# The second block's MLP: three quarters of the down products by seven products in 512-feature blocks

## The chip, the cores and the metric

One core of a Trainium2 chip runs the whole program. The metric is the device time of an execution in microseconds. TensorE (PE) multiplies, VectorE (DVE), ScalarE (ACT) and GpSimd (POOL) work beside it, and SyncE (SP) issues the weight stream's transfers.

## The reference

The program is a hybrid decoder of two layers ("first block") and a two-layer diffusion transformer on its result ("second block"). Only the MLP of the second block's layers changes:

```python
def sq_relu_mlp(h, w1, w2):
    return jnp.square(jax.nn.relu(h @ w1)) @ w2
...
        x = x + g2 * sq_relu_mlp(h, w_mlp1[l], w_mlp2[l])
        if need_ctx:
            ...
            xc = xc + g2c * sq_relu_mlp(hc, w_mlp1[l], w_mlp2[l])
```

The model width is 1024 and the hidden width 4096. Layer 0 has 768 tokens (256 of a context, 512 of the sequence), and layer 1 only the 512, since the context is not needed after it. Everything is float32.

## The kernel before

Activations lie with the feature on the partition and the token along the row. A float32 product is made of three matmuls: every operand is split into a rounded upper part (`hi`) and a remainder (`lo`), and `hi x hi`, `hi x lo` and `lo x hi` are added up in PSUM. For the weights ACT makes `w_hi` from the loaded `w_raw` (`split`, L1505), and POOL subtracts to get `w_lo` (`lower`, L589), four operations of 256 columns a chunk.

Weights come as one stream of chunks of 128 x 1024 numbers, in the order in which PE uses them. `w_raw` has two slots: SP loads the next chunk into a slot when `lo_ready` tells that POOL is done with the one before. `w_hi` and `w_lo` have four slots (`RING`): ACT splits chunk n+4 when `chunk_used` tells that PE has used chunk n. All queues run in the order of the code, and a wait holds up what stands behind it.

The second block's MLP runs in quarters of 1024 hidden features: eight up chunks (`normed`, matmuls at L1028 to L1030), each making 128 hidden features for all tokens from `c_hi`, `c_lo`; then eight down chunks (`hidden_chunk`, the same lines), each making 128 output features from the quarter's eight hidden tiles in `u2_hi`, `u2_lo`. In layer 0 a weight tile is used for 512 columns and then again for 256 (the context); in layer 1 for 512. The first three up chunks of a layer are worked together, while the norm ahead of them is still arriving (`first_normed`); the last quarter's down products are `hidden_last`, where the next norm begins.

After an up chunk ACT takes the positive part into `sq_2` (L2085 context, L2086 sequence), splits the next weights, and makes `u2_hi` (L2089); DVE squares (L2977) and makes `u2_lo` (L2970). After a down chunk DVE adds the scaled PSUM bank to the streams `cx` and `x` (L2910, L2912), once a quarter for each output tile. PSUM has eight banks of 512 numbers; `bank_read` tells PE that a bank is free. The waits are semaphores, and the order is written out by hand.

## Time and profile before

| | us |
|---|---|
| Median of 3 runs | 3364.2 |
| Lowest and highest run | 3360.8, 3364.57 |
| The profiled execution, first to last instruction (span) | 3361.6 |
| PE busy in it | 3318.0 |
| POOL, DVE, ACT busy in it | 1799.5, 1644.2, 1223.8 |

The span is that of one profiled execution and ends with the last instruction; the median lies 2.6 us above it. Busy time is the union of an engine's instructions, and PE's weight loads (PEld) run beside its matmuls. In a timeline a matmul's record reaches past the start of the next one, so the distance of two starts is what one costs. A release ("<-") names what ended an engine's idle time. Layer 0's MLP lies at about 2081 to 2630 us of the span, layer 1's at about 2992 to 3355.

### The profile page before, as it was taken

What the parts mean: (1) busy time and instruction counts of PE and PEld (TensorE: products, weight loads), DVE (VectorE), ACT (ScalarE), POOL (GpSimd) and SP (SyncE); (2) the same over time, 40 slices, a digit from 0 to 9 for tenths busy, and PEclk for the clock granted to TensorE, in tenths of its full rate; (3) what the DMA queues carried; (4) which work ended last, traced back from release to release, by engine and by line L of the source; (5) the groups of instructions that cost most, each with busy time, mean ns of one, the idle gap of its engine ahead of it and who ended that gap; (6) DMA issues with size and microseconds to landing.
All of it is one profiled execution on the core that took longest, in us unless ns stands there. A gap on an engine that the chain in (4) does not pass through costs nothing.

```text
span 3361.6 us, 49896 instructions
## 1 busy us (share of the span) xinstructions
PE 3318.0 (99%) x17394; PEld 2747.4 (82%) x17394; DVE 1644.2 (49%) x2565; ACT 1223.8 (36%) x1991; POOL 1799.5 (54%) x2004
## 2 busy tenths in 40 slices
PE   8999999999999999999999999999999999999999
PEld 6778888888767888888888878888888788788887
DVE  4543257788544238778856445211212664442113
ACT  4433342224434233323434553221212435543223
POOL 5325568887434558888465223433434464246555
PEclk9999999999999999999999999999999999999999
DMA  5213345454322335555353112222211442133333
GB/s 173 82 51 95 99 139 180 168 179 135 112 66 66 97 96 192 169 176 176 108 135 92 50 54 91 70 63 63 62 63 63 120 126 76 57 113 107 96 98 107
DMA packets 106428, 358.56 MB, mean 107 GB/s; under 512 B 12000, under 2 KB 22496, under 8 KB 104352
## 3 DMA queue, kind: packets, MB, share of 16 engines
q1 hardware_dynamic: 71712, 257.13, 24.1%
q10 hardware_dynamic: 34560, 99.30, 9.2%
q8 instruction: 103, 1.69, 0.2%
q14 instruction: 53, 0.43, 0.0%
HBM read 336.79 MB, written 8.59 MB: 103 GB/s over the span
## 4 chain that ended last, share of the span: by engine, by line
PE 92%; issue 4%; DVE 2%; POOL 1%; ACT 1%; DMA 0%; ACTq 0%; POOLq 0%; DVEq 0%
PE ps L1028 9%; PE ps L1029 9%; PE ps L1030 9%; PE ps L683 8%; PE ps L685 8%; PE ps L684 8%; PE ps L937 3%; PE ps L939 3%; PE ps L938 3%; PE ps L1136 3%; PE ps L1137 3%; PE ps L1138 3%; PE ps L707 2%; PE ps L708 2%; PE ps L709 2%
## 5 line engine op out<-in xcount | busy, mean ns | idle before, releaser
L589 POOL TENSOR_TENSOR w_lo<-w_raw,w_hi 128x256 fp32r<-128x256 f32 x1904 | 1692.0, 921 | 1518.9 <-ACT w_hi L1505 1505.2
L1505 ACT ACTIVATE w_hi<-w_raw 128x1024 fp32r<-128x1024 f32 x472 | 498.7, 1057 | 730.6 <-PE ps L1030 328.8
L683 PE MATMUL ps<-h_hi,w_hi 128*128 128x512 f32 x944 | 373.3, 395 | 0.0
L685 PE MATMUL ps<-h_hi,w_lo 128*128 128x512 f32 x944 | 368.6, 391 | 0.0
L684 PE MATMUL ps<-h_lo,w_hi 128*128 128x512 f32 x944 | 368.6, 390 | 0.0
L2371 DVE SCALAR_TENSOR_TENSOR ada_junk<-ada_w,c_silu 128x1024 f32<-128x1024 f32 x192 | 320.2, 1668 | 3.3
L1136 PE MATMUL ps<-c_hi,w_hi 128*128 128x512 f32 (+1 forms) x832 | 298.4, 359 | 5.6 <-DVE vm L2630 3.2
L1137 PE MATMUL ps<-c_lo,w_hi 128*128 128x512 f32 (+1 forms) x832 | 285.9, 344 | 0.0
L1138 PE MATMUL ps<-c_hi,w_lo 128*128 128x512 f32 (+1 forms) x832 | 285.7, 343 | 0.0
L1028 PE MATMUL ps<-c_hi,w_hi 128*128 128x512 f32 (+1 forms) x792 | 279.1, 352 | 3.1 <-DVE c_lo L2542 3.1
L1029 PE MATMUL ps<-c_lo,w_hi 128*128 128x512 f32 (+1 forms) x792 | 278.3, 351 | 0.0
L1030 PE MATMUL ps<-c_hi,w_lo 128*128 128x512 f32 (+1 forms) x792 | 276.5, 349 | 0.0
L1029 PE MATMUL ps<-u_lo,w_hi 128*128 128x512 f32 (+1 forms) x784 | 276.2, 352 | 0.0
L1028 PE MATMUL ps<-u_hi,w_hi 128*128 128x512 f32 (+1 forms) x784 | 276.1, 352 | 0.0
L1030 PE MATMUL ps<-u_hi,w_lo 128*128 128x512 f32 (+1 forms) x784 | 274.3, 350 | 0.0
L2977 DVE TENSOR_TENSOR hf<-sq 128x768 f32<-128x768 f32 (+1 forms) x64 | 55.0, 859 | 320.4 <-ACT sq L2086 319.9
L684 PEld LDWEIGHTS ps<-h_lo,w_hi 128*128 128x128 f32 x944 | 178.2, 189 | 39.4 <-issue 2.4
L683 PEld LDWEIGHTS ps<-h_hi,w_hi 128*128 128x128 f32 x944 | 178.2, 189 | 38.8 <-issue 2.4
L685 PEld LDWEIGHTS ps<-h_hi,w_lo 128*128 128x128 f32 x944 | 177.9, 188 | 37.3
L937 PE MATMUL ps<-u_hi,w_hi 128*128 128x512 f32 x512 | 199.4, 389 | 0.0
L939 PE MATMUL ps<-u_hi,w_lo 128*128 128x512 f32 x512 | 199.2, 389 | 0.0
L938 PE MATMUL ps<-u_lo,w_hi 128*128 128x512 f32 x512 | 199.2, 389 | 0.0
(384 smaller groups left out, 6141.3 us busy)
## 6 DMA issues: line engine op xcount, KB each, us to landing
w_raw<-in_w SPq DMA_DIRECT2D x476, 512.0 KB, 3.6
ada_w<-in_ada ACTq DMA_DIRECT2D x96, 512.0 KB, 3.6
zs<-stage ACTq DMA_DIRECT2D x52, 128.0 KB, 2.1
m_row<-m_spill ACTq DMA_DIRECT2D x16, 384.0 KB, 5.4
wq_row<-wq_spill ACTq DMA_DIRECT2D x16, 384.0 KB, 5.4
x_spill<-x ACTq DMA_DIRECT2D x2, 2048.0 KB, 6.9
zs_m<-zm ACTq DMA_DIRECT2D x32, 128.0 KB, 2.1
bias<-in_rpb ACTq DMA_DIRECT2D x8, 512.0 KB, 3.5
```

The lines of the kernel that those rows point to most:

```text
L589: last = nc.gpsimd.tensor_tensor(w_lo[:, j, c], w_raw[:, j % RAW, c], w_hi[:, j, c].bitcast(F), ALU.subtract)
L683: nc.tensor.matmul(bank, w_hi[:, j, w], rhs_hi[:, k, :], start=(k == 0), stop=False)
L684: nc.tensor.matmul(bank, w_hi[:, j, w], rhs_lo[:, k, :], start=False, stop=False)
L685: last = nc.tensor.matmul(bank, w_lo[:, j, w], rhs_hi[:, k, :], start=False, stop=(k == n - 1))
L1028: nc.tensor.matmul(bank, w_hi[:, j, w], hi[:, part], start=(k == 0), stop=False)
L1029: nc.tensor.matmul(bank, w_hi[:, j, w], lo[:, part], start=False, stop=False)
L1030: return nc.tensor.matmul(bank, w_lo[:, j, w], hi[:, part], start=False, stop=(k == KT - 1))
L1136: nc.tensor.matmul(bank, w_hi[:, j, w], c_hi[:, k, part], start=(k == 0), stop=False)
L1137: nc.tensor.matmul(bank, w_hi[:, j, w], c_lo[:, k, part], start=False, stop=False)
L1138: return nc.tensor.matmul(bank, w_lo[:, j, w], c_hi[:, k, part], start=False, stop=(k == KT - 1))
L1505: nc.scalar.activation(w_hi[:, j, :], w_raw[:, j % RAW, :], ACT.Copy).then_inc(hi_ready, 1)
L2371: nc.vector.scalar_tensor_tensor(ada_junk[:, :], ada_w[:, s, :], 0.5, c_silu[:, v, :], ALU.mult, ALU.mult, accum_out=mod_3[:, v, s:s + 1]) ...
```

## The change

For three of the four quarters of both layers the down products are made by a scheme of seven products (Strassen in Winograd's form) in place of eight. A block is 512 hidden features (four tiles) by two output tiles (a "pair") by all tokens. The weight part of a pair, 2 x 2 quads of 256 columns, and the hidden part, 2 x 2 quarters by tile and by half of the tokens, are combined by additions; seven products of the combinations follow, and their sums give the four results. There are six blocks a layer, each with four pairs.

- The stream's order: an up chunk ahead, then for each block four up chunks (the fourth is the next block's first) and four pair chunks, each of two output tiles by 512 features. The number of chunks and of bytes stays. The last quarter stays as it was, with its first up chunk made ahead.
- PE: for each pair seven products of 2 x 3 matmuls, of half the tokens (384 columns in layer 0, 256 in layer 1), on three banks. Products 0, 5, 1 and 6 run on into one bank, 4 and 3 into another, 2 into a third. Before each further product on a bank PE waits until DVE has read it (`seventh_read`). The first two products of a block wait for the remainders of the hidden sums (`tokens_lo`).
- DVE: four sums of 256 columns for each pair's weights (`part_sums_of`, which waits for `parts_free`); for each two hidden tiles four sums of half the tokens and two remainders of four and three of them (`token_sums_of`); and seven additions from PSUM to the streams for each pair (`sevens_onto`), in place of one for each output tile and quarter. The additions to the first half of the tokens are two instructions in layer 0 (context, sequence).
- ACT: `s_hi`, 768 columns for each pair, ahead of `w_hi`; and the upper parts of the token sums, in place of `u2_hi`.
- POOL: `s_lo`, three more operations of 256 columns for each pair, ahead of the four of `w_lo`; its loop over the stream is cut around the blocks.
- The neighborhood attention shares semaphores with the first block's attention (`ns_ready` becomes `sc_ready`, and so on, with other counts), to free some for the new ones.

```diff
+SEVENS = (0, 1)
+BLOCK_FF, HALF_BLOCKS = 4, D_FF // 512 - 2
+QUAD = 2 * P
...
+    def mlp_by_sevens(up, down):
+        tile(up, 0)
+        for b in range(HALF_BLOCKS):
+            for t in range(1, BLOCK_FF + 1):
+                tile(up, (b * BLOCK_FF + t) * P)
+            rows = [np.concatenate([np.arange(t * P, (t + 1) * P) for t in (b * BLOCK_FF + e, b * BLOCK_FF + e + 2)]) for e in range(2)]
+            for m in range(0, KT, 2):
+                put(*[block(down, rows[e], np.arange(t * P, (t + 1) * P)) for t in (m, m + 1) for e in range(2)])
...
+            def lower_parts(g, j, pair):
+                pool.wait_ge(parts_hi, pair + 1)
+                for a in range(0, 3 * QUAD, LOWER):
+                    c = slice(a, a + LOWER)
+                    last = nc.gpsimd.tensor_tensor(s_lo[j][:, c], s_raw[:, c], s_hi[j][:, c].bitcast(F), ALU.subtract)
+                last.then_inc(parts_free, 1)
+                lower(g, j)
...
+                    for m in range(BLOCK_FF):
+                        lower_parts(*down_at(g + b * 2, m), pair_of(L, b, m))
+                    for j in range(1, RING):
+                        lower(g + b * 2 + 2, j)
+                    lower(g + b * 2 + 3, 0)
...
+            def seventh(bank, j, main, part, quad, wide, fresh, sums):
+                hi, lo = (w_hi[:, j, :], w_lo[:, j, :]) if main else (s_hi[j], s_lo[j])
+                for e in range(2):
+                    if sums:
+                        pe.wait_ge(tokens_lo, sums[e])
+                    w = slice(part * QUAD + e * P, part * QUAD + (e + 1) * P)
+                    t_h, t_l = t_hi[:, e, quad, 0:wide], t_lo[:, e, quad, 0:wide]
+                    nc.tensor.matmul(ps[:, bank, 0:wide], hi[:, w], t_h, start=(fresh and e == 0), stop=False, skip_group_check=True)
+                    nc.tensor.matmul(ps[:, bank, 0:wide], hi[:, w], t_l, start=False, stop=False, skip_group_check=True)
+                    last = nc.tensor.matmul(ps[:, bank, 0:wide], lo[:, w], t_h, start=False, stop=(e == 1), skip_group_check=True)
+                return last
+            def down_by_sevens(L, b, g, need_ctx):
+                wide = wide_half(need_ctx)
+                normed(g + 1, 0, need_ctx)
+                for m in range(BLOCK_FF):
+                    at, j = down_at(g, m)
+                    done = pair_of(L, b, m) * 6
+                    sums = [sums_of(L, b, e) * 2 for e in range(2)]
+                    run, second, third = SEVEN_BANKS[m % 2]
+                    arrive(at, j)
+                    if m < 2:
+                        pe.wait_ge(bank_read[m + 2], g + 3)
+                    else:
+                        pe.wait_ge(bank_read[m - 1], g + 4)
+                        pe.wait_ge(seventh_read, pair_of(L, b, m - 1) * 6)
+                    seventh(run, j, True, 0, 0, wide, True, None if m else [n + 1 for n in sums]).then_inc(seventh_ready, 1)
+                    seventh(third, j, True, 2, 4, wide, True, None if m else [n + 2 for n in sums]).then_inc(seventh_ready, 1)
+                    pe.wait_ge(seventh_read, done + 1)
+                    seventh(run, j, False, 1, 5, wide, False, None).then_inc(seventh_ready, 1)
+                    pe.wait_ge(seventh_read, done + 2)
+                    seventh(third, j, False, 2, 3, wide, False, None).then_inc(seventh_ready, 1)
+                    pe.wait_ge(seventh_read, done + 3)
+                    seventh(run, j, False, 0, 1, wide, False, None).then_inc(seventh_ready, 1)
+                    seventh(second, j, True, 1, 2, wide, True, None).then_inc(seventh_ready, 1)
+                    pe.wait_ge(seventh_read, done + 5)
+                    seventh(run, j, True, 3, 6, wide, False, None).then_inc(chunk_used, 1)
...
+            def mlp_by_sevens(L, g, need_ctx):
+                down_by_sevens(L, 0, g, need_ctx)
+                with pe.Fori(1, HALF_BLOCKS) as b:
+                    up_after_sevens(L, b, g + b * 2, need_ctx)
+                    down_by_sevens(L, b, g + b * 2, need_ctx)
...
+                def split_parts(g, j, pair):
+                    act.wait_ge(chunk_used, g * RING + (j + 1))
+                    act.wait_ge(part_sums, pair * 4 + 4)
+                    nc.scalar.activation(s_hi[j][:, :], s_raw[:, :], ACT.Copy).then_inc(parts_hi, 1)
+                    nc.scalar.activation(w_hi[:, j, :], w_raw[:, j % RAW, :], ACT.Copy).then_inc(hi_ready, 1)
+                def tokens_upper(L, b, e):
+                    n, wide = sums_of(L, b, e), wide_half(need_ctx)
+                    act.wait_ge(token_sums, n * 4 + 2)
+                    nc.scalar.activation(t_hi[:, e, 0:4, 0:wide], hid[:, 0:4 * wide].rearrange("p (q t) -> p q t", q=4), ACT.Copy).then_inc(tokens_hi, 1)
+                    act.wait_ge(token_sums, n * 4 + 4)
+                    nc.scalar.activation(t_hi[:, e, 4:7, 0:wide], t_sum[:, :, 0:wide], ACT.Copy).then_inc(tokens_hi, 1)
+                def positive(g, j):
+                    at = j % 2 * 2 * wide_half(need_ctx)
+                    act.wait_ge(chunk_used, g * RING + (j + 1))
+                    if need_ctx:
+                        nc.scalar.activation(hid[:, at:at + CTX], ps[:, 4 + j, 0:CTX], ACT.Relu)
+                    nc.scalar.activation(hid[:, at + ALL - SEQ - lo:at + ALL - lo], ps[:, j, :], ACT.Relu).then_inc(bank_read[j], 1)
+                def block_of_sevens(L, b, g):
+                    for j in range(1, RING):
+                        if j == 2:
+                            act.wait_ge(tokens_lo, sums_of(L, b, 1) * 2)
+                        positive(g, j)
+                        split_parts(g, j, pair_of(L, b, j - 1))
+                        if j % 2:
+                            tokens_upper(L, b, j // 2)
+                    act.wait_ge(tokens_lo, sums_of(L, b, 2) * 2)
+                    positive(g + 1, 0)
+                    split_parts(g + 1, 0, pair_of(L, b, RING - 1))
+                    for m in range(BLOCK_FF):
+                        split(*down_at(g, m))
...
+                def part_sums_of(g, j, pair):
+                    a11, a12, a21, a22 = [w_raw[:, j % RAW, a * QUAD:(a + 1) * QUAD] for a in range(4)]
+                    s3, s2, s4 = [s_raw[:, a * QUAD:(a + 1) * QUAD] for a in range(3)]
+                    dve.wait_ge(raw_ready[j % RAW], g * 32 + 16 * (j // RAW + 1))
+                    if not isinstance(pair, int) or pair:
+                        dve.wait_ge(parts_free, pair)
+                    nc.vector.tensor_tensor(s3, a11, a21, ALU.subtract).then_inc(part_sums, 1)
+                    nc.vector.tensor_tensor(a21, a21, a22, ALU.add).then_inc(part_sums, 1)
+                    dve.wait_ge(part_sums, pair * 4 + 1)
+                    nc.vector.tensor_tensor(s2, a22, s3, ALU.subtract).then_inc(part_sums, 1)
+                    dve.wait_ge(part_sums, pair * 4 + 3)
+                    nc.vector.tensor_tensor(s4, a12, s2, ALU.subtract).then_inc(part_sums, 1)
...
+                def token_sums_of(b, e):
+                    n, done = sums_of(L, b, e), squares_before(L) + 2 * e
+                    b11, b12, b21, b22 = [hid[:, a * wide:(a + 1) * wide] for a in range(4)]
+                    t1, t2, t4 = [t_sum[:, a, 0:wide] for a in range(3)]
+                    dve.wait_ge(v2_ready, b * BLOCK_FF + (done + 1))
+                    nc.vector.tensor_tensor(t1, b12, b11, ALU.subtract).then_inc(token_sums, 1)
+                    dve.wait_ge(v2_ready, b * BLOCK_FF + (done + 2))
+                    nc.vector.tensor_tensor(b12, b22, b12, ALU.subtract).then_inc(token_sums, 1)
+                    dve.wait_ge(token_sums, n * 4 + 1)
+                    nc.vector.tensor_tensor(t2, b22, t1, ALU.subtract).then_inc(token_sums, 1)
+                    dve.wait_ge(token_sums, n * 4 + 3)
+                    nc.vector.tensor_tensor(t4, b21, t2, ALU.subtract).then_inc(token_sums, 1)
+                    dve.wait_ge(tokens_hi, n * 2 + 1)
+                    nc.vector.tensor_tensor(t_lo[:, e, 0:4, 0:wide], hid[:, 0:4 * wide].rearrange("p (q t) -> p q t", q=4),
+                                            t_hi[:, e, 0:4, 0:wide].bitcast(F), ALU.subtract).then_inc(tokens_lo, 1)
+                    dve.wait_ge(tokens_hi, n * 2 + 2)
+                    nc.vector.tensor_tensor(t_lo[:, e, 4:7, 0:wide], t_sum[:, :, 0:wide], t_hi[:, e, 4:7, 0:wide].bitcast(F),
+                                            ALU.subtract).then_inc(tokens_lo, 1)
...
+                def sevens_onto(b, g, m):
+                    at, j = down_at(g, m)
+                    done = pair_of(L, b, m) * 6
+                    run, second, third = SEVEN_BANKS[m % 2]
+                    dve.wait_ge(seventh_ready, done + 1)
+                    onto_first(2 * m, run).then_inc(seventh_read, 1)
+                    dve.wait_ge(seventh_ready, done + 2)
+                    onto_second(2 * m + 1, third).then_inc(seventh_read, 1)
+                    dve.wait_ge(seventh_ready, done + 3)
+                    onto_second(2 * m, run).then_inc(seventh_read, 1)
+                    dve.wait_ge(seventh_ready, done + 4)
+                    dve.wait_ge(seventh_read, done + 3)
+                    onto_second(2 * m, third).then_inc(seventh_read, 1)
+                    dve.wait_ge(seventh_ready, done + 5)
+                    onto_second(2 * m + 1, run).then_inc(seventh_read, 1)
+                    if m == 0:
+                        squared(g + 1, 0)
+                    dve.wait_ge(seventh_ready, done + 6)
+                    onto_first(2 * m, second).then_inc(seventh_read, 1)
+                    dve.wait_ge(chunk_used, at * RING + (j + 1))
+                    onto_first(2 * m + 1, run).then_inc(bank_read[j], 1)
+                def block_of_sevens(b, g):
+                    for j in range(1, RING):
+                        part_sums_of(*down_at(g, j - 1), pair_of(L, b, j - 1))
+                        squared(g, j)
+                        if j % 2:
+                            token_sums_of(b, j // 2)
+                    part_sums_of(*down_at(g, RING - 1), pair_of(L, b, RING - 1))
+                    for m in range(BLOCK_FF):
+                        sevens_onto(b, g, m)
```

`down_at` gives the group and slot of a pair's chunk, `pair_of` and `sums_of` the running counts, `wide_half` half of the tokens; `up_after_sevens` waits for the banks of the pair before and calls `normed`; `squared` is DVE's square in place; `onto_first` and `onto_second` add a bank to the first and second half of the tokens. `SEVEN_BANKS` takes two sets of banks in turn.

## Rows read from the trace of the kernel before

**Rows 1.** The page: span, busy time of each engine, the weight stream's loads (KB each, us).

```profile
span 3361.6 us, 49896 instructions
...
PE 3318.0 (99%) x17394; PEld 2747.4 (82%) x17394; DVE 1644.2 (49%) x2565; ACT 1223.8 (36%) x1991; POOL 1799.5 (54%) x2004
...
w_raw<-in_w SPq DMA_DIRECT2D x476, 512.0 KB, 3.6
```

**Rows 2.** Windows in the MLPs: us, PE, PEld, DVE, ACT, POOL busy, PEclk, DMA, GB/s.

```profile
2150.84:2218.03 67.19, 67.19 (x386) 58.79 (x385) 10.96 (x17) 10.09 (x11) 24.03 (x32) 1.00 0.21 64
2218.03:2285.23 67.20, 67.20 (x386) 58.80 (x385) 13.35 (x15) 19.72 (x29) 26.78 (x32) 1.00 0.20 62
...
3088.80:3132.32 43.52, 43.52 (x193) 36.04 (x192) 9.40 (x14) 15.77 (x22) 23.83 (x32) 1.00 0.31 96
```

**Rows 3.** Timeline of PE: start us, duration us, engine, line, names.

```profile
2087.60 0.28 PE L1029 MATMUL ps<-c_lo,w_hi 128*128 128x256 f32 x1
...
2092.38 0.28 PE L1030 MATMUL ps<-c_hi,w_lo 128*128 128x256 f32 x1
```

**Rows 4.** Lines by form, window 2040:2640: busy us, mean ns, idle before.

```profile
L2554 DVE TENSOR_TENSOR squares<-squares,squares 128x256 f32<-128x256 f32 x2 | 0.8, 416 | 0.0
...
L2977 DVE TENSOR_TENSOR hf<-sq 128x768 f32<-128x768 f32 x32 | 31.3, 977 | 198.3 <-ACT sq L2086 198.3
...
L2910 DVE SCALAR_TENSOR_TENSOR cx<-ps,mod,cx 128x256 f32 x24 | 11.6, 484 | 165.8 <-PE ps L1030 165.8
...
L2089 ACT ACTIVATE u_hi<-hf 128x768 f32 x32 | 27.1, 846 | 5.7 <-DVE hf L2977 5.7
...
L2086 ACT ACTIVATE sq<-ps 128x512 f32<-128x512 f32 x32 | 18.9, 592 | 0.0
```

**Rows 5.** Timeline of DVE and POOL: first block's MLP; the last row second block's.

```profile
597.75 12.81 POOL L589 TENSOR_TENSOR w_lo<-w_raw,w_hi 128x256 fp32r<-128x256 f32 x10
...
606.42 0.69 DVE L2410 TENSOR_TENSOR tmp<-ps,rb_now 128x512 f32<-128x512 f32 x1
...
654.90 1.76 DVE L2371 SCALAR_TENSOR_TENSOR ada_junk<-ada_w,c_silu 128x1024 f32<-128x1024 f32 x1
655.54 1.72 POOL L589 TENSOR_TENSOR w_lo<-w_raw,w_hi 128x256 fp32r<-128x256 f32 x1
...
659.13 1.06 DVE L2399 TENSOR_TENSOR tmp<-stage 128x512 f32<-128x512 f32 x1 [0.78 <-ACT stage L1694]
660.11 0.68 DVE L2385 TENSOR_TENSOR u_lo<-tmp,u_hi 128x512 f32 x1
660.12 1.26 POOL L589 TENSOR_TENSOR w_lo<-w_raw,w_hi 128x256 fp32r<-128x256 f32 x1 [0.48 <-ACT w_hi L1505]
...
2202.57 2.81 POOL L589 TENSOR_TENSOR w_lo<-w_raw,w_hi 128x256 fp32r<-128x256 f32 x4 [5.47 <-ACT w_hi L1505]
```

**Rows 6.** One tile's instructions, hf_c: duration ns min/median/max.

```profile
L2542 DVE SCALAR_TENSOR_TENSOR c_lo<-hf_c,mod,c_hi x24: 472/480/1037, 2075.6 to 2999.4; 128x256 fp32r<-128x256 f32 x24
```

**Rows 7.** Timeline of ACT and DVE after an up chunk, layer 1.

```profile
3105.32 0.60 ACT L2086 ACTIVATE sq<-ps 128x512 f32<-128x512 f32 x1 [3.33 <-PE ps L1030]
...
3105.95 0.69 DVE L2977 TENSOR_TENSOR hf<-sq 128x512 f32<-128x512 f32 x1 [4.15 <-ACT sq L2086]
```

**Rows 8.** Timeline of DVE and PE where PE waits for c_lo.

```profile
2993.43 1.04 DVE L2542 SCALAR_TENSOR_TENSOR c_lo<-hf_c,mod,c_hi 128x256 fp32r<-128x256 f32 x1
...
2994.52 0.39 PE L1028 MATMUL ps<-c_hi,w_hi 128*128 128x256 f32 x1 [1.08 <-DVE c_lo L2542]
2994.75 0.28 PE L1029 MATMUL ps<-c_lo,w_hi 128*128 128x256 f32 x1
```

**Rows 9.** Windows where PE starves and after: as rows 2.

```profile
1990.70:1993.10 2.40, 0.04 (x1) 0.04 (x1) 1.14 (x4) 2.40 (x6) 0.19 (x1) 1.00 0.00 0
1993.70:1997.10 3.40, 3.40 (x17) 2.83 (x16) 1.71 (x3) 2.87 (x5) 2.01 (x3) 0.50 0.16 17
...
2997.20:3004.00 6.80, 6.51 (x29) 6.39 (x29) 3.06 (x8) 2.60 (x5) 2.69 (x4) 0.50 0.20 75
```

More of the change, by code:

```diff
@@ L670, in _ @@
                 at = g0 + (TAIL + 7) // RING
+                if L in SEVENS:
+                    with pool.Fori(at, g0 + G_UP) as g:
+                        for j in range(RING):
+                            lower(g, j)
+                    lower_sevens(L, g0 + G_UP)
+                    at = g0 + G_UP + 2 * HALF_BLOCKS + 2
             with pool.Fori(at, CHUNKS // RING) as g:
@@ new lines, in mlp_by_sevens @@
+                def mlp_by_sevens(L, g):
+                    positive(g, 0)
+                    split(g, 0)
+                    block_of_sevens(L, 0, g)
+                    with act.Fori(1, HALF_BLOCKS) as b:
+                        block_of_sevens(L, b, g + b * 2)
+                    last, two, before = g + 2 * HALF_BLOCKS, 2 * wide_half(need_ctx), (QUARTERS - 1) * KT
+                    for i in range(KT):
+                        at, j = last + i // RING, i % RING
+                        if i:
+                            if i >= 2:
+                                act.wait_ge(ulo_ready, tiles_before(L) + i - 1)
+                            positive(at, j)
+                            split(at, j)
+                        act.wait_ge(v2_ready, squares_before(L) + before + i + 1)
+                        nc.scalar.activation(u2_hi[:, i, lo:ALL], hid[:, i % 2 * two:(i % 2 + 1) * two], ACT.Copy).then_inc(uhi_ready, 1)
@@ L2097, in _ @@
+                if L in SEVENS:
+                    mlp_by_sevens(L, g0 + G_UP)
+                else:
+                    with act.Fori(0, QUARTERS - 1) as q:
+                        up_2(q)
+                        with act.Fori(0, 2) as i:
+                            for j in range(RING):
+                                split(g0 + q * 4 + i + (G_UP + 2), j)
+                    up_2(QUARTERS - 1)
                 done = g0 + G_UP + 4 * QUARTERS - 2
```

184 lines of the change are left out of this document (131 added, 53 removed).

## The prediction

> **What bounds the kernel now.** I read the head of the page first: PE is busy 3318.0 of 3361.6 us [rows 1], so the end is set by PE's queue and only what shortens or stalls that queue counts. Then the stretches of the two layers whose MLP changes [rows 2]: eight chunks take 67.20 us in layer 0 (768 tokens) and 43.52 us in layer 1 (512), up or down alike, with PE busy in all of it. The other engines have room on average: in the layer-1 stretch of an up half DVE is busy 9.40, ACT 15.77, POOL 23.83 of 43.52 us. So the change gains what it takes off PE, as long as the work that it adds to DVE, ACT and POOL arrives in time. That has to be followed in order; averages don't show it.
>
> **PE's products.** In a run of equal matmuls the starts lie 119.7 ns apart at 256 columns (41 starts, 2087.60 to 2092.38 [rows 3]); at 512 it is 43.52 us / 192 = 226.7 ns [rows 2]. 384 columns don't occur; the middle is 173.2 ns, with the two rows as its bounds, and I take the middle, since time per column is all but constant. A block of 512 features has 4 pairs x 7 products x 2 x 3 = 168 matmuls. Layer 0: 6 x 168 x 173.2 ns = 174.6 us in place of 3 x 67.20 = 201.6, 4.5 us less a block. Layer 1: 6 x 168 x 119.7 ns = 120.7 in place of 130.6, 1.65 a block. Both: 36.9 us, which alone would give 3327. Chunks, bytes and loads stay in number.
>
> **Waits inside a pair.** Products 5, 3, 1 and 6 run onto a bank that DVE must have read since, with one product of another bank between. Layer 1: a product lasts 6 x 0.12 = 0.72 us. The record of a 256-column matmul goes 0.16 us past its pitch (0.28 against 0.12 [rows 3]), an engine starts about 0.04 after what it waited for [rows 7], the read is 0.48 (256 columns, PSUM [rows 4]), and PE starts 0.05 after DVE's end and loses 0.11 at its first matmul (2994.47 to 2994.52, next start 0.23 later [rows 8]): 0.84 against 0.72. So 0.13 us is lost at 5, 1 and 6 (3 gains the time that 5 has lost), 0.39 a pair: 1.6 us a block, nearly the whole gain of layer 1. Layer 0: a product is 1.04 us; only the first read, in two parts for context and tokens (0.75), is late, by 0.07: 0.3 a block. Bounds: 0, if ends are modelled late, and twice this.
>
> **DVE and POOL at the same tiles.** Now the rows that decide. POOL subtractions of 256 columns with nothing beside them come 0.70 apart (four in 2.81), but one of 1.26 stands beside a 512-column DVE operation and one of 1.72 beside a 1024-column one [rows 5]. DVE's pay too: 1.06 at 512 columns [rows 5] against 0.69 [rows 7], and at 256 the median 0.48 grows to 1.04 [rows 6]. One from PSUM inside an unbroken POOL run stays at 0.69 (606.42 [rows 5]). So where both engines are ready, a DVE operation on two SBUF tiles and a POOL one take turns, and a turn costs 0.70 + 0.25 per 256 columns: 0.95 at 256, 1.08 at 384; a longer DVE operation costs its own time + 0.53. The new reads from PSUM stay free of this, but all sums and remainders on DVE are of the two-tile kind, and they are released by the same events as POOL's. The Trainium skill (SBUF — State Buffer, "Who interferes with whom") names this: a DVE instruction with two SBUF inputs and a GpSimd one that reads SBUF share a port, and the later one blocks for the whole of the other. The trace agrees that it waits, but by about 0.52 us where the POOL record lasts some 0.74; by whole instructions a turn at 256 would be 1.16 and the forecast about 20 us later.
>
> **The chain of a block.** PE can't begin a block's products before the remainders of four hidden tiles exist. Zero is the end of up chunk 1; ahead of the products lie chunks 2, 3 and the next block's first. Layer 1 / layer 0, in us, single prices from [rows 4 to 7], widths between by a straight line (0.27 per 256 columns on DVE, 0.21 on ACT):
> relu on ACT 0.8 / 1.1; square on DVE 0.7 / 1.0 (at 1.5 / 2.1). Four token sums on DVE while POOL runs the seven subtractions of pair 0: 3.8 / 4.3 (5.3 / 6.4). Two wide remainders, 1.2 + 0.5 and about 1.2 in layer 1, 2.3 and 1.9 in layer 0 (8.2 / 10.6); ACT, which waits for them before relu 2, holds up s_hi of pair 1 behind it. Part sums of pair 1, two in collision in layer 1, fewer in layer 0: 2.6 / 2.0 (10.8 / 12.6). ACT's s_hi, 768 columns, 0.9 (11.7 / 13.5). POOL's three s_lo, 2.2 (13.9 / 15.7); DVE waits for them (`parts_free`), and square 3 and the second token sums are queued behind that wait. Part sums of pair 2 against POOL's w_lo of pair 1: 4 x 0.95 = 3.8 (17.7 / 19.5). Square 3: 0.7 / 1.0; token sums against pair 2's subtractions 3.8 / 4.3 (22.2 / 24.8). First remainder 1.7 / 2.3 (23.9 / 27.1): PE waits from 16.7 on in layer 1. Second remainder 1.2 / 1.9, part sums of pair 3 2.6 / 1.7 (27.7 / 30.7), and only then the first read from PSUM, 0.5 / 0.75, and PE's restart 0.16: product 5 starts at 28.3 / 31.6. Undisturbed it would start three chunks and two products after zero, 17.8 / 27.3. Lost: 10.5 us a block in layer 1, 4.3 in layer 0. For the raw slots: a slot's load is issued when POOL is done with it, pair 0's near 9.5 in layer 1, and a load lands 3.6 us after its issue [rows 1], so 13.1 against 13.9: no loss, 1 us to spare.
>
> **First blocks, clock, the rest.** In a layer's first block chunks 0 to 2 end together, one chunk fewer lies ahead, and tile 0's own relu, square and split come first (2.5): 8.4 + 2.5 = 10.9 us more in layer 0, 5.4 + 2.5 = 7.9 in layer 1. The clock: after a stretch of 2.40 us with PE at 0.04 busy the granted clock is 0.50 (1.2 GHz) for 3.40 us, and after a starved stretch before 2997.2 for 6.80 us [rows 9]; at half the clock such a stretch loses 1.7 to 3.4 us if all of it is work. A 7.4 us wait in each block of layer 1 and 12 us in layer 0's first should do the same: 7 times, of which part falls in waiting anyway; I take 2 us each (0 to 3.4), 14. Shared semaphores, the split POOL loop and the last quarter (one tile computed earlier, same chunks and orders) have waits already met behind other chunks: 0.
>
> **Sum.** Layer 0: 6 x (-4.5 + 0.3 + 4.3) + 10.9 + 2 = 13.5. Layer 1: 6 x (-1.65 + 1.6 + 10.5) + 7.9 + 12 = 82.6. Together +96 on the profiled 3361.6, 3458; the median stands 2.6 above the profiled execution, so 3460. With a quarter more or less of the chain's loss and the clock's bounds: 3420 to 3500.
>
> **Rivals.**
> - Collisions are off the path (not slower). Place: token sums and part sums; price per operation 0.53. If DVE got its tile first every time, the chain would end at 18.2 / 22.4: 0.4 us a block lost in layer 1, none in layer 0, first blocks 8 + 6, clock 2: 6 x (-4.2) + 6 x 0.35 + 16 = -7, 3357. For it: POOL has idle time in every stretch [rows 2]. Against: POOL's start and DVE's have the same releaser. It decides below about one eighth of the collisions, as layer 1 then pays 60 us times that share.
> - Half of them: layer 1 +45, layer 0 -20: 3389.
> - The added work hides altogether and only the waits inside pairs stay: -36.9 + 11.4, 3338. It needs a chain 10 us shorter than its rows.
> - PE's waits keep the clock at half for whole blocks of products, 20.1 us each at most: over 3500.
> - That the products aren't fewer is excluded by the count above.
>
> **How the numbers follow.** Forecast 0.60 (3460), half 0.13, off the path 0.12, all hidden 0.10, clock 0.05. The bound between faster, same and slower is 0.2%, about 7 us and what a measurement of this kernel can tell from no change. Faster: 0.10 + half of 0.12 = 0.16. Same: 0.06. Slower: 0.78. A range from 3355 to 3500 leaves out the hidden case, part of the off-the-path one and the last, 0.2 in all.
>
> **What would show it.** PE's steady pitch near 0.173 and 0.120 in the products; in each layer-1 block of 52 to 54 us a PE wait of 6 to 8 us for DVE's t_lo and one of 2 to 4 us at product 5; layer 0's blocks near 67; DVE's 256-column sums near 0.95 where POOL runs. Wrong it is if PE never waits for t_lo, if those sums stay at 0.42, or if POOL's run of pair 1 is over before DVE's part sums of pair 2.

## The result, and the profile of the changed kernel

The changed kernel takes 3450.4 us, the median of four runs (3449.87 to 3451.28), against 3364.4 us for the kernel before, run beside it (3360.8 to 3366.82). The ratio is 1.0256, with a 95% interval of 1.0242 to 1.027. The change makes the program 86 us slower.

The head of the page of the changed kernel, which answers to [rows 1]:

```profile
span 3449.5 us, 51521 instructions
...
PE 3326.4 (96%) x17682; PEld 2790.3 (81%) x17682; DVE 2039.6 (59%) x3189; ACT 1282.2 (37%) x2039; POOL 1959.8 (57%) x2148
```

The span grew by 87.9 us and PE's busy time by 8.4. So PE has hardly more work; it stands still, or it works at the lower clock. Two windows of each kernel tell in which layer. The first window of each begins with the first matmul of layer 0's MLP, the second with that of layer 1's, and it ends with the span. First the kernel before (columns: us, busy time of PE, PEld, DVE, ACT and POOL, granted clock, DMA share, GB/s):

```profile
2081.24:2991.96 910.72, 901.12 (x5501) 773.94 (x5500) 326.66 (x548) 309.87 (x504) 380.33 (x460) 1.00 0.26 80
2991.96:3361.60 369.64, 358.87 (x1687) 301.45 (x1686) 99.44 (x158) 115.60 (x159) 201.44 (x264) 0.98 0.31 97
```

Then the changed kernel, with the same columns:

```profile
2084.18:3008.47 924.29, 888.68 (x5358) 780.75 (x5356) 539.72 (x884) 341.32 (x528) 466.03 (x532) 0.99 0.26 79
3008.47:3449.50 441.03, 378.66 (x2119) 336.45 (x2118) 282.07 (x446) 143.21 (x183) 277.77 (x336) 0.90 0.26 81
```

Layer 0 costs 13.6 us more, layer 1 71.4 us more, and layer 0's MLP begins 2.9 us later. That last part lies within the scatter: the ten kernels of the experiments below have the changed kernel's code up to this point, and in their profiled executions the MLP begins at 2081.1 to 2084.2 us. DVE's time in layer 1 has almost trebled, and PE's mean clock there is 0.90.

What PE waited for in the changed kernel from layer 0's MLP on (engine, what it was to do, who released it: us in all, times, longest):

```profile
PE ps L1172 <- DVE t_lo L3230: 46.5, 7, 11.8
PE ps L1172 <- DVE x L3241: 28.5, 12, 2.5
...
PE ps L1172 <- DVE t_lo L3233: 2.0, 5, 0.4
```

Two waits make up most of it: the first remainder of the hidden sums (`t_lo`, 46.5 us), and the first read of a bank (`x`, 28.5 us in twelve waits, one in each block). Both end with DVE. The lower clock comes on top.

A steady block of each layer, in windows: up chunks, then products. The first two rows are a block of layer 0, the next two one of layer 1, the last the stretch at the lower clock inside that one:

```profile
2376.60:2410.19 33.59, 33.59 (x193) 29.41 (x193) 24.84 (x28) 14.27 (x17) 22.93 (x23) 1.00 0.16 47
2410.19:2444.55 34.36, 31.57 (x171) 30.59 (x169) 23.20 (x45) 5.85 (x7) 16.88 (x22) 0.95 0.25 76
...
3193.97:3215.80 21.83, 21.83 (x98) 18.08 (x97) 16.02 (x21) 8.13 (x10) 15.86 (x18) 1.00 0.22 71
3215.80:3248.39 32.59, 25.39 (x169) 24.23 (x168) 23.59 (x40) 9.15 (x10) 21.00 (x27) 0.79 0.25 81
...
3218.30:3231.90 13.60, 8.38 (x37) 8.05 (x38) 10.59 (x15) 4.04 (x5) 11.30 (x13) 0.50 0.16 60
```

A block stands where eight chunks stood, so these are to be held against 67.20 and 43.52 us [rows 2]: 67.95 in layer 0, 54.42 in layer 1. The up chunks take what they took. All of the loss is in the products.

Inside that layer-1 block, DVE from the end of up chunk 1 (3199.42) to the first reads. In a timeline a row is: start, duration, engine, line, operation, names, shapes, and the idle time before it with its releaser. L3203 to L3208 are part sums, L3214 is the square, L3222 to L3228 are token sums, L3230 and L3233 the remainders, L3241 the first read of a bank:

```profile
3200.31 0.69 DVE L3214 TENSOR_TENSOR hid<-hid 128x512 f32<-128x512 f32 x1 [0.99 <-ACT hid L2264]
3200.92 0.42 DVE L3222 TENSOR_TENSOR t_sum<-hid 128x256 f32<-128x256 f32 x1
3201.26 0.97 DVE L3224 TENSOR_TENSOR hid<-hid 128x256 f32<-128x256 f32 x1
...
3209.55 0.69 DVE L3214 TENSOR_TENSOR hid<-hid 128x512 f32<-128x512 f32 x1
3212.76 0.94 DVE L3203 TENSOR_TENSOR s_raw<-w_raw 128x256 f32<-128x256 f32 x1 [2.52 <-POOL s_lo L722]
3213.62 0.95 DVE L3204 TENSOR_TENSOR w_raw<-w_raw 128x256 f32<-128x256 f32 x1
...
3216.26 0.68 DVE L3214 TENSOR_TENSOR hid<-hid 128x512 f32<-128x512 f32 x1
...
3219.28 1.75 DVE L3230 TENSOR_TENSOR t_lo<-hid,t_hi 128x1024 fp32r<-128x1024 f32 x1
3220.94 1.47 DVE L3233 TENSOR_TENSOR t_lo<-t_sum,t_hi 128x768 fp32r<-128x768 f32 x1
3222.34 0.95 DVE L3203 TENSOR_TENSOR s_raw<-w_raw 128x256 f32<-128x256 f32 x1
...
3225.39 0.47 DVE L3241 SCALAR_TENSOR_TENSOR x<-ps,mod,x 128x256 f32<-128x256 f32 x1
```

POOL in the same stretch (L722 are the remainders `s_lo`, L646 those of `w_lo`):

```profile
3201.09 2.62 POOL L722 TENSOR_TENSOR s_lo<-s_raw,s_hi 128x256 fp32r<-128x256 f32 x3 [2.51 <-ACT s_hi L2247]
...
3210.59 2.13 POOL L722 TENSOR_TENSOR s_lo<-s_raw,s_hi 128x256 fp32r<-128x256 f32 x3 [2.03 <-ACT s_hi L2247]
3212.68 3.38 POOL L646 TENSOR_TENSOR w_lo<-w_raw,w_hi 128x256 fp32r<-128x256 f32 x4
```

A sum of 256 columns takes 0.42 us where POOL stands still and mostly 0.94 to 0.97 where POOL runs; the last of four then takes 0.83 to 0.84. Once it has the first relu, DVE stands idle once, 2.52 us, for POOL's `s_lo`. The square of tile 3 runs at 3216.26, although chunk 3 was done at about 3210.3; it stood behind that wait and behind four part sums. Last, four more part sums stand between the remainders and the first read.

PE in the same stretch:

```profile
3216.03 0.28 PE L1174 MATMUL ps<-t_hi,w_lo 128*128 128x256 f32 x1
3221.07 0.58 PE L1172 MATMUL ps<-t_hi,w_hi 128*128 128x256 f32 x1 [4.76 <-DVE t_lo L3230]
...
3225.92 0.58 PE L1172 MATMUL ps<-t_hi,s_hi 128*128 128x256 f32 x1 [2.44 <-DVE x L3241]
3226.30 0.41 PE L1173 MATMUL ps<-t_lo,s_hi 128*128 128x256 f32 x1
3226.52 0.41 PE L1174 MATMUL ps<-t_hi,s_lo 128*128 128x256 f32 x1
```

PE waits 4.76 us after three matmuls, and 2.44 us again at product 5. The starts then lie 0.21 to 0.22 us apart where they lay 0.12 before the wait. That is the clock.

### The profile page after: what moved, and what is told of

The parts are those of the page before. It is cut to its first block, busy times and chain, and to the rows that moved or that the text cites. A ratio compares the mean times of both kernels' runs of the same rounds, so it can differ in the third digit from the quotient of the medians.

```text
span 3449.5 us, 51521 instructions
## 1 busy us (share of the span) xinstructions
PE 3326.4 (96%) x17682; PEld 2790.3 (81%) x17682; DVE 2039.6 (59%) x3189; ACT 1282.2 (37%) x2039; POOL 1959.8 (57%) x2148
## 3 DMA queue, kind: packets, MB, share of 16 engines
q8 instruction: 101, 1.65, 0.2%
## 4 chain that ended last, share of the span: by engine, by line
PE 48%; POOL 26%; issue 21%; DVE 2%; ACT 1%; DMA 0%; POOLq 0%; ACTq 0%; DVEq 0%; SPq 0%
POOL w_lo L646 24%; PE ps L769 4%; PE ps L770 4%; PE ps L771 4%; PE ps L1284 3%; PE ps L1285 3%; PE ps L1286 3%; POOL s_lo L722 2%; PE ps L1114 2%; PE ps L1115 2%; PE ps L1116 2%; PE ps L1023 2%; PE ps L1024 2%; PE ps L1025 2%; PE ps L1605 1%
## 5 line engine op out<-in xcount | busy, mean ns | idle before, releaser
L646 POOL TENSOR_TENSOR w_lo<-w_raw,w_hi 128x256 fp32r<-128x256 f32 x1904 | 1737.0, 943 | 1341.3 <-ACT w_hi L1657 1327.6
L1657 ACT ACTIVATE w_hi<-w_raw 128x1024 fp32r<-128x1024 f32 x424 | 448.0, 1057 | 699.0 <-PE ps L1174 255.3
L1284 PEld LDWEIGHTS ps<-c_hi,w_hi 128*128 128x128 f32 x832 | 158.2, 190 | 38.9 <-issue 15.1
L722 POOL TENSOR_TENSOR s_lo<-s_raw,s_hi 128x256 fp32r<-128x256 f32 x144 | 117.4, 842 | 105.1 <-ACT s_hi L2247 105.1
L1172 PE MATMUL ps<-t_hi,w_hi 128*128 128x384 f32 (+1 forms) x384 | 127.7, 332 | 49.9 <-DVE t_lo L3230 46.5
L1286 PEld LDWEIGHTS ps<-c_hi,w_lo 128*128 128x128 f32 x832 | 158.2, 190 | 19.2
```

Source lines behind the costliest of these rows:

```text
L646: last = nc.gpsimd.tensor_tensor(w_lo[:, j, c], w_raw[:, j % RAW, c], w_hi[:, j, c].bitcast(F), ALU.subtract)
L1284: nc.tensor.matmul(bank, w_hi[:, j, w], c_hi[:, k, part], start=(k == 0), stop=False)
L1286: return nc.tensor.matmul(bank, w_lo[:, j, w], c_hi[:, k, part], start=False, stop=(k == KT - 1))
L1657: nc.scalar.activation(w_hi[:, j, :], w_raw[:, j % RAW, :], ACT.Copy).then_inc(hi_ready, 1)
```

## The experiments

The theory was that of the prediction: PE starves for a chain on DVE. The chain is long because DVE's two-tile operations take turns with POOL's and because part sums stand ahead of the remainders and of the first read. The rivals were that one layer does it all; that it is the number of operations or the waits inside pairs, whatever collides; that it is the clock; and that DVE's order doesn't matter as long as the same work collides somewhere. The runs came in three groups. In each group the kernel before ran on the same chip: 3367.1, 3363.5 and 3364.2 us. Where a run is set against the changed kernel below, that kernel is taken at 1.0256 times the group's before (3453, 3450 and 3450 us).

**Each layer alone.** The two edits:

```diff
-SEVENS = (0, 1)
+SEVENS = (0,)
...
-SEVENS = (0, 1)
+SEVENS = (1,)
```

> Sevens in layer 0 alone, layer 1 as before. Chain theory: layer 0 pays about 14 us of the 86 (in the trace of the changed kernel the way from layer 0's MLP to layer 1's is 13.6 us longer, and layer 1's part 71.4), so 3375 to 3382. Rival, a cost that every pair carries on PE (waits between products): both layers pay alike, 24 pairs each, so about 3407.

Layer 0 alone took 3380.1 us, a ratio of 1.0039 (1.0024 to 1.0053), which is 13 us more than before.

> Sevens in layer 1 alone. Chain theory: 71 us over the kernel before, 3433 to 3440. Rival, a cost alike for every pair: about 3407. If the two single layers don't add up to the whole 86 us, something is shared between them that neither theory has.

Layer 1 alone took 3437.8 us, a ratio of 1.0208 (1.0191 to 1.0225), 71 us more. The two add to 84 of the 86 us. The rival by which both pay alike, 3407 each, is out. An action of one layer on the other, or a cost outside of the MLPs, doesn't show; each of the two intervals reaches some 5 us to either side.

**Without the collisions, layer 1.** One tile of each two-tile operation on DVE is replaced with an idle PSUM bank; counts, shapes and waits stay. For example:

```diff
+                    still = ps[:, 4, 0:QUAD]
-                    nc.vector.tensor_tensor(s3, a11, a21, ALU.subtract).then_inc(part_sums, 1)
+                    nc.vector.tensor_tensor(s3, still if L else a11, a11 if L else a21, ALU.subtract).then_inc(part_sums, 1)
...
-                    nc.vector.tensor_tensor(t1, b12, b11, ALU.subtract).then_inc(token_sums, 1)
+                    nc.vector.tensor_tensor(t1, still if L else b12, b11, ALU.subtract).then_inc(token_sums, 1)
```

> Both layers by sevens; in layer 1 one operand of each DVE operation on two SBUF tiles (part sums, squares, token sums, remainders) comes from a PSUM bank that nobody writes, so layer 1's MLP no longer computes the reference's numbers; waits, counts, widths and order stay. Collision theory: DVE's 256-column sums fall from 0.95 to about 0.42 us, product 5 starts 18 to 19 us after the end of up chunk 1 in place of 26.5, the clock stays up, layer 1's steady block is 44 to 46 us in place of 54.3, and the kernel takes 3380 to 3395. Rival, the order of the queues alone makes the chain, whatever the sums cost: block over 51 us, 3430 to 3450.

It took 3392.3 us, a ratio of 1.0077 (1.006 to 1.0093): 61 of layer 1's 71 us are gone. A steady layer-1 block of this run, as windows (up chunks, products):

```profile
3119.28:3141.13 21.85, 21.85 (x98) 18.09 (x97) 13.41 (x28) 11.50 (x14) 16.11 (x23) 1.00 0.28 94
3141.13:3163.70 22.57, 21.70 (x170) 20.77 (x168) 15.31 (x33) 5.58 (x6) 14.85 (x22) 1.00 0.32 94
```

The block takes 44.42 us where it took 54.42, with the clock at 1.00. DVE and POOL in the same block, side by side:

```profile
3137.49 0.41 DVE L3230 TENSOR_TENSOR hid<-ps,hid 128x256 f32<-128x256 f32 x1
3137.82 0.41 DVE L3232 TENSOR_TENSOR t_sum<-ps,t_sum 128x256 f32<-128x256 f32 x1
3138.27 0.42 DVE L3234 TENSOR_TENSOR t_sum<-ps,t_sum 128x256 f32<-128x256 f32 x1
...
3137.66 2.15 POOL L722 TENSOR_TENSOR s_lo<-s_raw,s_hi 128x256 fp32r<-128x256 f32 x3
```

The same sums take 0.41 us beside POOL's run, and POOL's three take 2.15, which is its undisturbed pace of about 0.70 each [rows 5]. So it is the second SBUF tile that collides, not DVE's work as such. The number of operations and the waits inside pairs were all still there, and with them a block is only 0.9 us longer than 43.52. That rival is out. Most of what layer 1 still loses lies in its first block, whose products take 31.2 us, 9.5 above half of 43.52.

**The clock, layer 1.** In the waits of a block's first pair PE gets matmuls of its own onto the idle bank, 32 and then 16 of 256 columns:

```diff
+            def fill(j, wide, n):
+                for i in range(n):
+                    nc.tensor.matmul(ps[:, 4, 0:wide], w_hi[:, j, 0:P], t_hi[:, 0, 0, 0:wide], start=True, stop=True, skip_group_check=True)
...
+                        if e:
+                            fill(j, wide, extra)
                         pe.wait_ge(tokens_lo, sums[e])
...
+                    if L and m == 0:
+                        fill(j, wide, 16)
                     pe.wait_ge(seventh_read, done + 1)
```

> Both layers by sevens; in layer 1 PE fills its waits at a block's first pair with matmuls into a bank that nobody reads: 32 of 256 columns ahead of the wait for the second remainders, 16 ahead of the wait for the first read. Clock theory: the granted clock stays at full in steady blocks of layer 1, products 5 to 6 of the first pair take 3.9 us in place of 6.3, 2.4 us a block and about 3 in the first: 3433 to 3438. Rival, the half clock costs nothing since PE waits then anyway: 3450 as without the filling. Rival, the filling itself is late: over 3452.

It took 3439.4 us, a ratio of 1.0213 (1.0196 to 1.023), 14 us below the changed kernel and a little above the upper end of what was expected. A steady block (up chunks, products):

```profile
3186.97:3208.83 21.86, 21.86 (x98) 18.09 (x97) 15.99 (x21) 8.13 (x10) 15.86 (x18) 1.00 0.24 71
3208.83:3239.15 30.32, 27.99 (x217) 26.60 (x216) 23.20 (x40) 9.16 (x10) 21.55 (x27) 1.00 0.29 88
```

The clock stays at 1.00 and the products take 30.32 us in place of 32.59. The clock is thus a part of the loss, 2.3 us a block; the chain, with the waits inside pairs, is the rest.

**A second buffer for the part sums.** The only wait of DVE for POOL on the chain is that for `s_raw`:

```diff
-    s_raw = sb("s_raw", DYN + 49 * KB + 512, [3 * QUAD])
+    s_raw = [sb(f"s_raw{i}", DYN + at, [3 * QUAD]) for i, at in enumerate((49 * KB + 512, 60 * KB))]
...
-                        dve.wait_ge(parts_free, pair)
+                        dve.wait_ge(parts_free, pair - 1)
```

> Both layers, the order of the change kept; only the raw part sums (s_raw) get a second buffer, so that DVE's part sums of pair 2 wait for POOL's remainders of pair 0 instead of pair 1. Theory (the wait of DVE for POOL is a link of the chain, 2.52 us idle ahead of the part sums of pair 2 in a layer-1 block of the changed kernel): the first remainder t_lo1 comes up to 2.5 us earlier, a layer-1 block takes 52 to 53 us instead of 54.3, layer 0 gains under 1 us a block: 8 to 18 us less than the changed kernel, 3436 to 3447 against 3367 for the kernel before. Rival (the wait only covers for collisions: earlier part sums fall onto POOL's w_lo and cost as much more): within 4 us of the changed kernel.

It took 3445.0 us, a ratio of 1.024 (1.0223 to 1.0257), some 5 us below the changed kernel; the two intervals overlap. The theory's 8 to 18 us didn't come, and the rival's bound of 4 us can't be told from it. DVE in a steady layer-1 block of this run:

```profile
3209.68 0.73 DVE L3203 TENSOR_TENSOR s_raw<-w_raw 128x256 f32<-128x256 f32 x1 [2.04 <-DMA w_raw<-in_w]
...
3214.12 0.95 DVE L3222 TENSOR_TENSOR t_sum<-hid 128x256 f32<-128x256 f32 x1
3214.99 0.94 DVE L3224 TENSOR_TENSOR hid<-hid 128x256 f32<-128x256 f32 x1
```

The wait for POOL (2.52 us) has become a wait for the load of the same weights (2.04), and the token sums that took 0.41 now take 0.95, as they meet POOL's run.

**DVE's order, both layers.** The square of tile 3 no longer stands behind the part sums of pair 2. These move in between the reads of pair 0, and those of pair 3 between the reads of pair 1; ACT makes `t_hi` ahead of `s_hi`:

```diff
-                    for j in range(1, RING):
-                        part_sums_of(*down_at(g, j - 1), pair_of(L, b, j - 1))
-                        squared(g, j)
-                        if j % 2:
-                            token_sums_of(b, j // 2)
-                    part_sums_of(*down_at(g, RING - 1), pair_of(L, b, RING - 1))
+                    part_sums_of(*down_at(g, 0), pair_of(L, b, 0))
+                    squared(g, 1)
+                    token_sums_of(b, 0)
+                    squared(g, 2)
+                    part_sums_of(*down_at(g, 1), pair_of(L, b, 1))
+                    squared(g, 3)
+                    token_sums_of(b, 1)
...
                     onto_second(2 * m, run).then_inc(seventh_read, 1)
+                    if m < 2:
+                        part_sums_of(*down_at(g, m + 2), pair_of(L, b, m + 2), (0,))
```

> Both layers, one buffer as in the change; only the order of DVE and ACT is changed: part sums of pair 1 and the third square no longer stand behind part sums of pair 2, which move into the reads of pair 0, part sums of pair 3 into those of pair 1, and ACT makes the upper halves of the tokens ahead of those of the weights. Theory (DVE's order decides, what stands ahead of the remainders and of the first read): t_lo1 comes 3 to 5 us earlier in layer 1 and the first read directly after t_lo2, a layer-1 block takes 48 to 50 us instead of 54.3 and a steady layer-0 block 64 to 65.5 instead of 68: 45 to 60 us less than the changed kernel, 3393 to 3408 against 3367 before. Rival (the amount of colliding work decides, wherever it stands, since the same sums now delay the reads of pairs 0 and 1 or the weights of pairs 2 and 3): under 15 us less, 3438 or more.

It took 3424.5 us, a ratio of 1.0182 (1.0165 to 1.0199): some 25 us below the changed kernel, between the two expectations. The theory was right in layer 0, the rival in layer 1. Layer 0's steady blocks fell to 63.5 us. Layer 1's stayed at 54.5 to 54.8.

> Both layers, the new order of DVE and ACT and the second buffer of s_raw together. Theory: with the part sums behind the tokens the wait for the buffer is no longer on the chain (pair 3's sums wait for POOL's remainders of pair 2 in the reads of pair 1, about 1 us in layer 1): 0 to 8 us less than the new order alone, 3388 to 3406 against 3367 before. Rival (the two gains add, since the waits are different ones): 8 to 18 us less than the new order alone.

With the second buffer as well, which is the kernel whose rows are shown next, it took 3422.8 us, a ratio of 1.0173 (1.0156 to 1.019). That buffer is worth nothing that can be measured here either. A layer-1 block of it, whose up chunks run from 3165.92 to 3187.79 (5.47 us each); two rows of DVE, three of ACT, one of DVE:

```profile
3174.68 0.42 DVE L3206 TENSOR_TENSOR s_raw<-w_raw 128x256 f32<-128x256 f32 x1 [8.12 <-DMA w_raw<-in_w]
...
3185.78 0.84 DVE L3213 TENSOR_TENSOR s_raw<-w_raw,s_raw 128x256 f32<-128x256 f32 x1
...
3186.66 0.85 ACT L2247 ACTIVATE s_hi<-s_raw 128x768 fp32r<-128x768 f32 x1 [4.62 <-DVE s_raw L3213]
3187.41 1.04 ACT L2248 ACTIVATE w_hi<-w_raw 128x1024 fp32r<-128x1024 f32 x1
3188.36 0.58 ACT L2264 ACTIVATE hid<-ps 128x512 f32<-128x512 f32 x1
...
3188.97 1.27 DVE L3219 TENSOR_TENSOR hid<-hid 128x512 f32<-128x512 f32 x1 [2.34 <-ACT hid L2264]
```

Chunk 3 was done at 3182.3, but its relu runs at 3188.36: on ACT it stands behind `s_hi` of pair 1, for which ACT waits 4.62 us, until DVE has made the part sums. These began late, since already those of pair 0 waited for their load (8.12 us idle, ended by it). A load lands 3.6 us after its issue [rows 1], which goes back to about 3171, and POOL, which frees the slots and now does pair 3's work later, was at `w_lo` until 3170.8. The square that was taken out from behind one wait stood behind another.

**The wait that took its place, both layers.** On top of the order and buffers of `tokens_two`, ACT makes relu 3 ahead of pair 1's `s_hi`, and DVE pair 1's part sums ahead of the square of tile 2 (`early` is true in every block here; in a layer's first block DVE also makes pair 0's part sums ahead of all squares):

```diff
                         positive(g, j)
+                        if early and j % 2:
+                            split_parts(g, j // 2 + 1, pair_of(L, b, j // 2))
                         if j % 2:
                             tokens_upper(L, b, j // 2)
...
                     token_sums_of(b, 0)
+                    if early:
+                        part_sums_of(*down_at(g, 1), pair_of(L, b, 1))
                     squared(g, 2)
```

> Both layers, the first block's order of l0_best in every block: relu 3 ahead of pair 1's upper halves on ACT, pair 1's part sums ahead of the third square on DVE. In tokens_two a layer-1 block stayed at 54.7 us, since relu 3 stood behind s_hi of pair 1 (4.6 us idle on ACT) and came 6 us after its chunk. Theory (that wait is what took the gain of the new order in layer 1): square 3 comes 2 to 4 us earlier, a layer-1 block takes 51 to 53 us, and the whole 3396 to 3410 where before is 3363.5 (ratio 1.010 to 1.014). Rival (the collisions of the same sums fill the time that is freed): layer-1 blocks of 54 us or more, 3412 to 3423.

It took 3402.3 us, a ratio of 1.0113 (1.0097 to 1.0128), within the theory's range. A steady layer-1 block (up chunks, products), and ahead of it the block of `tokens_two` that was shown above, in the same windows:

```profile
3165.92:3187.79 21.87, 21.87 (x99) 18.10 (x97) 11.19 (x17) 7.69 (x10) 14.56 (x19) 1.00 0.23 77
3187.79:3220.40 32.61, 24.93 (x170) 23.35 (x168) 23.61 (x43) 9.35 (x11) 19.41 (x26) 0.84 0.25 78
...
3152.40:3174.28 21.88, 21.88 (x98) 18.10 (x97) 13.63 (x19) 9.08 (x11) 16.30 (x20) 1.00 0.29 93
3174.28:3203.49 29.21, 24.04 (x169) 22.23 (x168) 22.64 (x42) 8.20 (x9) 20.20 (x25) 0.94 0.24 75
```

The new block is 51.09 us long, 3.4 less; the five steady ones average 51.4, 3.2 less. It isn't shorter because less collides. Of the 32 two-tile operations that DVE has in a block, those that take over 0.2 us longer than with POOL idle are 21 in the layer-1 block of the changed kernel shown above, 13 in that of `tokens_two` and 16 here. DVE's busy time says the same: 39.61, 34.80 and 36.27 us. The block of `tokens_two`, with 8 slow operations fewer, was no shorter (54.48 against 54.42); this one, with 3 more than that, is (0.9 us of the 3.4 are PE's busy time, at a higher clock). So the order counts by itself in layer 1, and the rival that only the amount of collisions counts is out there. But it counts for less: 3.2 us a block against the 10.0 of `no_collide`, and the block stays 7.6 us above its eight chunks. In layer 0 the order of `tokens_first` also took the slow operations of a block from 20 to 10, so there the two aren't separated.

**Layer 0 alone in the better order.** `SEVENS = (0,)` with the order and the second buffer of `tokens_two`:

> Layer 0 alone by seven products, with the new order and the second buffer; layer 1 as in the kernel before. Theory (layer 0's products have 4.5 us a block to gain, of which waits of about 3 us and the clock took more than all): steady blocks of 64 to 65.5 us against 67.2 for eight chunks before, first block still 8 to 11 us longer: 0 to 15 us faster than the kernel before, 3352 to 3367 against 3367. Rival (as much is lost in the reads of pairs 0 and 1 or at the weights of pairs 2 and 3 as is gained ahead): blocks of 67 to 68 and 5 to 13 us slower, 3372 to 3380.

It took 3354.1 us, a ratio of 0.9971 (0.9959 to 0.9982), 9 us faster than the kernel before. The steady blocks were better than expected (63.4 us), and the first one still had 40.8 us of products, against 29.9 later. Then the first block's own order was changed: part sums of pair 0 ahead of all squares, and relu 3 ahead of pair 1's `s_hi`, as above, in this block only.

```diff
+                    part_sums_of(*down_at(g, 0), pair_of(L, b, 0))
+                    if isinstance(b, int):
+                        squared(g, 0)
+                    squared(g, 1)
+                    token_sums_of(b, 0)
+                    if early:
+                        part_sums_of(*down_at(g, 1), pair_of(L, b, 1))
```

> Layer 0 alone by seven products, order and buffers as in l0_tuned in the later blocks; in the first block alone the part sums of pair 0 come ahead of all squares, those of pair 1 ahead of the third, and ACT makes relu 3 ahead of pair 1's upper halves. Theory (of the 10.9 us by which the first block's products are longer than the later ones' most is relu 3 standing behind s_hi of pair 1, which waits for DVE's sums, and part sums ahead of the second token sums): t_lo1 of the first block comes 5 to 8 us earlier, 4 to 8 us less than l0_tuned: 3346 to 3350 where before is 3363.5 (ratio 0.9948 to 0.996). Rival (the same sums collide as much in the new place, or the weights of pair 1 come late by as much): within 3 us of l0_tuned, ratio 0.9965 to 0.998.

It took 3349.9 us, against 3364.2: a ratio of 0.9955, 0.9942 to 0.9969. This kernel beats both the kernel before and the changed one, and its time is within the theory's range. Its interval overlaps that of `l0_tuned`; the rows show 3.5 us of gain in the first block, whose products went from 40.8 to 37.3 us as PE's wait for `t_lo` there went from 8.2 to 4.7, less than the 5 to 8 us expected. Its first block's products and then a steady block of layer 0 (up chunks, products), and all that PE waited for in the six blocks' MLP:

```profile
2127.03:2164.29 37.26, 32.42 (x170) 31.54 (x169) 28.56 (x53) 10.30 (x11) 24.81 (x31) 0.91 0.20 58
...
2291.32:2324.91 33.59, 33.59 (x193) 29.41 (x193) 20.08 (x25) 12.24 (x15) 17.28 (x20) 1.00 0.24 75
2324.91:2354.84 29.93, 29.77 (x171) 29.11 (x170) 22.23 (x48) 7.66 (x9) 17.31 (x25) 1.00 0.19 58
```

```profile
PE ps L1172 <- DVE t_lo L3237: 4.7, 1, 4.7
PE ps L1172 <- DVE x L3248: 0.5, 3, 0.2
```

A steady block takes 63.52 us in place of 67.20: 3.7 us of the 4.5 that the products were to save, with PE idle for 0.16 us in it.

## Why the prediction was right

The forecast was 3460 us, slower, in a range from 3355 to 3500. The measured 3450 is 10 below it, and the mechanism is the one that was forecast. Point by point:

**PE's products.** The pitch at 384 columns, which the trace of before did not have, is 173.4 ns (867 ns for five steps, in 2356 to 2376 us of the changed kernel); the middle of the two bounds gave 173.2. At 256 it is 119 to 120 ns, as in [rows 3]. The waits inside a pair were right as well: an undisturbed pair of layer 1 takes 5.38 us (a third of 16.14 for the last three pairs of the block shown) where 42 x 0.1197 + 0.39 gives 5.42, and one of layer 0 7.39 against 7.34.

**The turns.** 0.94 to 0.97 us at 256 columns where 0.95 was worked out from [rows 4, 5]; as the records overlap a little, four in a row take 3.6 us and not 3.8 (3212.76 to 3216.34). By whole instructions, as the Trainium skill has it ("SBUF — State Buffer", "Who interferes with whom": one of the two blocks for all of the other), it would be 1.16; the trace doesn't agree with that size. It agrees with the page's condition, two SBUF inputs: with one of them in PSUM the same sum took 0.41 beside POOL's run.

**The chain, layer 1.** Zero is the end of up chunk 1. Forecast and measured ends in the block shown, in us:

| | forecast | measured |
|---|---|---|
| first token sums | 5.3 | 4.6 |
| both remainders | 8.2 | 7.7 |
| part sums of pair 1 | 10.8 | 10.2 |
| `s_lo` of pair 1, for which DVE waits | 13.9 | 13.3 |
| part sums of pair 2 | 17.7 | 16.9 |
| second token sums | 22.2 | 19.9 |
| first, second remainder | 23.9, 25.1 | 21.6, 23.0 |
| part sums of pair 3 | 27.7 | 26.0 |
| product 5 | 28.3 | 26.5 |

Every link is there, in its order. The mis-sized term is mainly the number of collisions: of the second token sums two of four met no POOL operation, since POOL itself was waiting for `s_hi` (0.41 each in place of 0.95), and of the first one. Product 5 starts 8.7 us late where 10.5 were forecast; of that PE waits 4.8 us for `t_lo`, where the prediction's sign was 6 to 8, and 2.4 at product 5, where it was 2 to 4. The whole block adds up: 8.7 for the chain, 2.4 for the clock, 1.6 for waits inside pairs, less 1.65 saved, is 11.05 against 10.9 measured (54.42 less 43.52).

**Layer 1 as a whole** was forecast at +82.6 and measured at +71.4. Five steady blocks at 10.6 on average make 53; the first block's products take 39.0 us, 17.3 above half of its 43.52. The rest, 1 us, lies elsewhere in the layer. The 1.8 us by which the chain was forecast too long in a block, six times, are nearly all of the 11 us between the two numbers.

**Layer 0** was forecast at +13.5 and measured at +13.6, but that close a match is luck, since two errors cancel in it. The chain loses 3.2 us a block and not 4.3 (product 5 starts at 2347.54 in the block from 2342.22, and would have started 2.1 after its start). And the clock falls in four of its five steady blocks, at 1.6 us each, where the prediction had it fall in the first block alone, although by its own chain PE stood 4.3 us in every block and [rows 9] has a fall behind a stretch of 2.40 us. The first block costs 11.3 us more than a steady one, where 12.9 were forecast.

**The clock** was priced at 2 us a fall in seven blocks. In layer 1 it costs 2.3 us a block (the filled run) to 2.4 (by the rows). The price held, but not for the reason given. In layer 1's steady blocks the stretch at half the clock is 10 to 14 us long, not 3.4 to 6.8; in the block shown 5 us of it are waits, where it costs nothing.

**The raw slots** were counted at nothing, with 1 us to spare. In the changed kernel that was so; with a second buffer it was the next wait at once (2.04 us), and in the new order the first one (8.12). A margin of 1 us is a rival for every repair.

**The rivals.** That the collisions are off the path was given 0.12; `no_collide` shows what that would have been, 0.9 us a block above eight chunks against 0.4 forecast. The price of the collisions with all that follows from them is 10.0 us a block.

## What to carry to other kernels

Saving matmuls on a PE-bound kernel pays only where the operands of the saved form are ready in time, so follow the new work through each queue in order, and price each place where DVE reads two SBUF tiles beside a running POOL at one turn. Put what releases PE ahead of what is only needed later, on every engine of the chain; taking a wait away shows the next one, here a load, then a relu behind another wait. With its work in a better order, the change gained 0.45% in the layer with 768 tokens, where the up chunks of a steady block are long enough to cover the chain, and it gained in no order tried in the one with 512.

## What the runs showed of the hardware that was not expected

- TensorE's granted clock fell to 0.50 (1.2 GHz) after PE had stood still for only 0.4 and then 2.4 us in a layer-0 block, with three matmuls between: it is 0.50 from 2347.9 to 2351.3 in the changed kernel, when PE already works again. In the first of the five steady blocks of that layer, the one from 2174.28 to 2240.67, the same two waits left it at 1.00; why stays open. In a layer-1 block it stays there for 13.6 us, through two waits of 4.8 and 2.4 us with nine matmuls between them and on through four products of continuous work.
- Matmuls whose result nobody reads kept it at 1.00 (2.4 GHz) in the waits of layer 1's steady blocks, at 2.3 us a block less.
- A DVE operation with one PSUM and one SBUF input runs at its undisturbed 0.41 us beside POOL's subtractions, and these at theirs. The prediction had this from a single row; what was new is the price: a changed place of one input was worth 61 us.
